# Sum of squares on VectorE, root taken on columns, and x loaded a second time by token for the attention average

**Trace summary.** One profiled execution on the slowest core, in us unless ns is written; L12 is line 12 of the kernel. 1 busy time (PEld: TensorE's weight loads), 2 busy tenths in 40 slices (PEclk: granted clock), 3 DMA queues, 4 the chain that ended last, 5 costly groups with the idle time before them and its releaser, 6 DMA issues.

```text
span 447.7 us, 6799 instructions; the slowest of 8 cores (439.0 to 447.7 us)
## 1 busy us (share of the span) xinstructions
PE 418.2 (93%) x2302; PEld 283.5 (63%) x2302; DVE 252.8 (56%) x456; ACT 171.4 (38%) x245; POOL 22.6 (5%) x73
## 2 busy tenths in 40 slices
PE   3759999999999999999999999998999999999962
PEld 1223554555458899977679988988988544545320
DVE  0343246799998974787866335465011477676503
ACT  3500144969676672446431012110100558272200
POOL 2321000000000000000010000000000000000000
PEclk9968999999999999999999999999999599999997
DMA  8999999743545989999999665588899489999990
GB/s 197 313 337 329 325 327 330 274 151 137 200 165 196 281 284 285 318 322 341 337 342 320 258 220 173 190 261 269 277 332 311 148 274 310 341 335 340 342 307 29
DMA packets 17549, 121.19 MB, mean 271 GB/s; under 512 B 1955, under 2 KB 2467, under 8 KB 3181
## 3 DMA queue, kind: packets, MB, share of 16 engines
q1 hardware_dynamic: 14061, 95.60, 65.2%
q0 software_dynamic: 3456, 25.17, 16.7%
HBM read 120.50 MB, written 0.26 MB: 270 GB/s over the span
## 4 chain that ended last, share of the span: by engine, by line
PE 86%; DMA 10%; DVE 1%; SPq 1%; issue 1%; ACT 1%; DVEq 0%; ACTq 0%
PE ps L1218 21%; PE ps L1301 16%; PE ps L1426 6%; PE ps L1397 6%; DMA w_late<-w_down 6%; PE ps L1530 5%; DMA w_ring<-w_ada 4%; PE ps L1488 4%; PE ps L1490 4%; PE ps L1489 4%; PE ps L1309 4%; PE ps L1385 3%; PE ps L1263 2%; PE ps L1249 1%; PE ps L1278 1%; PE ps L1275 1%
## 5 line engine op out<-in xcount | busy, mean ns | idle before, releaser
L856 DVE SCALAR_TENSOR_TENSOR acc<-ada_w,c_pad,acc 128x512 f32<-128x512 f32 x84 | 63.0, 750 | 8.4 <-DVE acc L856 0.5
L1301 PE MATMUL ps<-h_t,w_ring 128*128 128x512 f32 x128 | 56.4, 593 | 0.0
L1301 PEld LDWEIGHTS ps<-h_t,w_ring 128*128 128x128 f32 x128 | 23.7, 190 | 26.8 <-issue 26.8
L1218 PEld LDWEIGHTS ps<-h_t,w_ring 128*128 128x128 f32 x288 | 32.6, 192 | 0.5 <-issue 0.5
L1218 PE MATMUL ps<-h_t,w_ring 128*128 128x96 f32 x288 | 32.8, 275 | 0.0
L1397 PE MATMUL ps<-qw,h_t 128*128 128x264 f32 x128 | 29.7, 387 | 0.0
L1426 PE MATMUL ps<-p_t,h_nat 128*128 128x264 f32 x128 | 28.9, 387 | 0.0
L1426 PEld LDWEIGHTS ps<-p_t,h_nat 128*128 128x128 f32 x128 | 24.2, 190 | 4.8 <-issue 0.8
L1490 PE MATMUL ps<-w_lo,h_split 128*66 128x512 f32 x68 | 26.7, 393 | 0.0
L1397 PEld LDWEIGHTS ps<-qw,h_t 128*128 128x128 f32 x128 | 24.0, 190 | 4.1
L442 DVE TENSOR_TENSOR w_lo<-w_ring,gf_hi 128x2048 fp32r<-128x2048 f32 x9 | 20.3, 2289 | 10.5 <-ACT gf_hi L434 10.5
(11 more groups left out here) (230 smaller groups left out, 667.8 us busy)
## 6 DMA issues: line engine op xcount, KB each, us to landing
ada_w<-w_ada POOLq DMA_DIRECT2D x24, 1024.0 KB, 7.8
w_ring<-w_uf SPq DMA_DIRECT2D x9, 1024.0 KB, 9.2
w_ring<-w_gf SPq DMA_DIRECT2D x9, 1024.0 KB, 12.0
w_ring<-w_down SPq DMA_DIRECT2D x9, 1024.0 KB, 23.2
w_ring<-w_ada SPq DMA_DIRECT2D x8, 1024.0 KB, 22.7
w_ring<-w_mg SPq DMA_DIRECT2D x8, 1024.0 KB, 16.1
w_ring<-w_xr SPq DMA_DIRECT2D x5, 1024.0 KB, 34.3
w_ring<-w_gr SPq DMA_DIRECT2D x5, 1024.0 KB, 5.6
```

The costliest lines, as they stand in the source:

```text
L856: ve.scalar_tensor_tensor(a, w[:, j], c_pad[:, k, 0:1], a, ALU.mult, ALU.add).then_inc(ada_part, 1)
L1218: ins = te.matmul(ps[:, bank, col:col + W], weight(name, tile0 + k), rhs(k), start=k == 0, stop=k == k_tiles - 1)
L1301: ins = te.matmul(ps[:, bank, :], weight("xr", KD * t + k), rhs(k), start=k == 0, stop=k == KD - 1)
```

**Timings so far.**

| | before |
|---|---|
| median of 3 runs | 445.76 us |
| the profiled execution, its own time | 449.25 us |
| its span on the slowest core | 447.7 us (cores: 439.0 to 447.7) |
| TensorE busy with matmuls | 418.2 us (93%) |
| VectorE / ScalarE busy | 252.8 us (56%) / 171.4 us (38%) |
| DMA | 121.19 MB, mean 271 GB/s |
| TensorE busy from 80 to 240 us | 159.98 of 160 us |
| TensorE busy from 0 to 32 us | 17.82 of 32 us |

**Task.**

```python
def rmsnorm(x, g):
    y = x * rsqrt(mean(x * x, axis=-1) + RMS_EPS)
    return y * g
def modulate(h, shift, scale):
    return h * (1 + scale) + shift

mod = silu(c) @ w_ada + b_ada                      # shift1, scale1, gate1, shift2, scale2, gate2
h = modulate(rmsnorm(x, g_norm1), shift1, scale1)  # 512 x 1024
xr, gr, q, k, v, fl, mg = split(h @ w_in)
hr = rg_lru(causal_dwconv(xr), ...)                # 10 tiles of 128 channels, a scan over the tokens
y_rnn = gelu(gr) * hr
y_attn = forgetting_attention(q, k, v, log_sigmoid(fl + b))
merged = sigmoid(mg_r) * (y_rnn @ w_proj_rnn) + sigmoid(mg_a) * (y_attn @ w_proj_attn)
x = x + gate1 * (merged @ w_out)
# then the ConvFFN with its own norm, and a final modulated norm
```

**Patch.** It changes four things. The transfer of x moves behind five weight chunks and is cut in eight, each channel block being squared by ScalarE as it lands. The squares of the eight blocks are added on VectorE, and four small matmuls give the sum by token as columns (one number a partition and token block); the root is taken on these 4 columns, spread on a diagonal and broadcast by one matmul (rs_rows). xr 0 and xr 1 are multiplied from x times gain only, and 1/rms and shift are applied to their drained panels. The transposes h_tr with their copies go; x is loaded once more by token (x_nat, 2 MB), 1/rms multiplies the probabilities as p_t is drained (now on VectorE), and gain and shift are applied as the average pv is drained.

```diff
-    o = [("ss1", 0, "D")]
-    o += [("ada_rows", 2, "A"), ("ada", 2, "D"), ("ada_rows", 3, "A"), ("ada", 3, "D"), ("xr", 0, "A"),
-          ("ada_rows", 0, "D"), ("ada_rows", 1, "D"), ("xr", 1, "A"), ("ada", 0, "D"), ("ada", 1, "D"),
-          ("shift_xr", 0, "D")]
+    o = [("ada_rows", 2, "A"), ("ada", 2, "D"), ("ada_rows", 3, "A"), ("ada", 3, "D"),
+         ("xr", 0, "A"), ("ss1", 0, "D"), ("xr", 1, "A"), ("rs_rows", 0, "A"), ("ada_rows", 0, "A"), ("ada_rows", 1, "A"),
+         ("ada", 0, "D"), ("ada", 1, "D"), ("shift_xr", 0, "D")]
...
-        if 1 <= t <= 2 * NB:
-            o += [("h_tr", t - 1, "A")]
...
         def _(sp):
-            for n in range(4):
-                sp.dma_start(x_t[:, 2 * n:2 * n + 2], x_in[:, 2 * n:2 * n + 2]).then_inc(x_loaded[n], 16)
             for n, (name, c) in enumerate(STREAM):
+                if n == N_ADA1 + 1:
+                    for k in range(KD):
+                        sp.dma_start(x_t[:, k], x_in[:, k]).then_inc(x_loaded[k], 16)
...
+                if (name, c) == ("gr", 1):
+                    wait_panel(sp, "xr", XR_EARLY - 1)
+                    sp.wait_ge(h_act, KD // 2)
+                    sp.wait_ge(h_dve, KD // 2)
+                    sp.dma_start(x_nat[:, :, :], x_nat_in).then_inc(nat_loaded, 16)
...
         VectorE, the start:
-            b = wait_panel(ve, "ss1", 0)
-            ve.tensor_scalar(ms1[:, :], ps[:, b, :], 1.0 / D, EPS, ALU.mult, ALU.add).then_inc(dve_drained, 1)
-            rsqrt(ms1[:, :], rs1[:, :], newton1[:, :], root1)
...
+            def scale_x(k):
+                ve.wait_ge(sq1_done, k + 1)
+                ve.tensor_scalar(x_t[:, k], x_t[:, k], gs1[:, k:k + 1], None, ALU.mult).then_inc(xg_done, 1)
+            def add_squares(k):
+                ve.wait_ge(sq1_done, k + 1)
+                if k > 1:
+                    ve.wait_ge(ss_step, k - 1)
+                ve.tensor_tensor(h_t[:, 0], h_t[:, 0], h_t[:, k], ALU.add).then_inc(ss_step, 1)
+            scale_x(0)
+            for n in range(1, 4):
+                scale_x(2 * n - 1)
+                add_squares(n)
+                scale_x(2 * n)
+            scale_x(KD - 1)
+            for k in range(4, KD):
+                add_squares(k)
+            b = wait_panel(ve, "ss1", 0)
+            ve.tensor_scalar(ms_cols, three(ps[:, b, 0:NB * W], NB)[:, :, 0], 1.0 / D, EPS, ALU.mult, ALU.add)\
+                .then_inc(dve_drained, 1)
+            rsqrt(ms_cols, rs_cols, newton_cols, root1)
+            ve.tensor_tensor(rs_diag[:, :, :], ident[:, :].unsqueeze(1).broadcast_to([P, NB, P]),
+                             rs_cols.unsqueeze(2).broadcast_to([P, NB, P]), ALU.mult).then_inc(diag_done, 1)
+            wait_drained(ve, "rs_rows", 0)
             for k in range(KD):
-                ve.scalar_tensor_tensor(x_t[:, k], x_t[:, k], gs1[:, k:k + 1], rs1[:, :], ALU.mult, ALU.mult)\
-                    .then_inc(xg_done, 1)
-            ada_rows(0)
-            ada_rows(1)
+                ve.tensor_tensor(h_t[:, k], x_t[:, k], rs1[:, :], ALU.mult).then_inc(hx_done, 1)
             ada_bias(0)
             ada_bias(1)
             wait_drained(ve, "ada", 1)
             for k in range(1, KD, 2):
-                ve.tensor_scalar(h_t[:, k], x_t[:, k], mod[:, M_SH1 + k:M_SH1 + k + 1], None, ALU.add).then_inc(h_dve, 1)
+                ve.wait_ge(hx_done, k + 1)
+                ve.tensor_scalar(h_t[:, k], h_t[:, k], mod[:, M_SH1 + k:M_SH1 + k + 1], None, ALU.add).then_inc(h_dve, 1)
+            for t in range(XR_EARLY):
+                wait_drained(ve, "xr", t)
+                ve.tensor_tensor(xr[t % 2][:, :], xr[t % 2][:, :], rs1[:, :], ALU.mult).then_inc(xr_scaled, 1)
...
         VectorE, the attention (before, ScalarE copied p_t, and both engines copied pv unchanged):
+            def scale_p(h):
+                b = wait_panel(ve, "p_t", h)
+                ve.tensor_tensor(p_t[:, :, Q * h:Q * h + Q], three(ps[:, b, 0:NB * Q], NB),
+                                 rs_cols.unsqueeze(2).broadcast_to([P, NB, Q]), ALU.mult).then_inc(dve_drained, 1)
...
+                ve.tensor_scalar(pv[half][:, k], ps[:, b, 0:HQ], gs1[:, k:k + 1], mod[:, M_SH1 + k:M_SH1 + k + 1],
+                                 ALU.mult, ALU.add).then_inc(dve_drained, 1)
...
         TensorE:
-                sum_of_squares("ss1", lambda k: h_t[:, k], T, lambda k: te.wait_ge(sq1_done, k // 2 + 1))
+                te.wait_ge(ss_step, KD - 1)
+                for kb in range(NB):
+                    ins = te.matmul(ps[:, bank, W * kb:W * kb + W], h_t[:, 0, P * kb:P * kb + P], ones[:, 0:W],
+                                    start=True, stop=True)
+            def run_rs_rows(_):
+                te.matmul(ps[:, bank, :], ones[:, :], rs_diag[:, :, :], start=True, stop=True).then_inc(panel_done, 1)
...
                     ins = te.matmul(ps[:, bank, :], weight("xr", KD * t + k), rhs(k), start=k == 0, stop=k == KD - 1)
+                    if (t, k) == (1, 3):
+                        run_ss1()
...
-                    ins = te.matmul(ps[:, bank, 0:HQ], h_nat[:, kb, P * k:P * k + P], p_t[:, kb, HQ * half:HQ * half + HQ],
+                    ins = te.matmul(ps[:, bank, 0:HQ], x_nat[:, kb, P * k:P * k + P], p_t[:, kb, HQ * half:HQ * half + HQ],
```

More of the change, by code:

```diff
@@ L137, in panel_order @@
     o += [("s", h, "D") for h in range(HH)]
-    o += [("s_t", NB, "D"), ("s_t", NB + 1, "D"), ("p_t", 0, "A"), ("p_t", 1, "A"), ("s_t", NB + 2, "D"),
-          ("pr", 0, "D"), ("s_t", NB + 3, "D"), ("p_t", 2, "A"), ("p_t", 3, "A"), ("pr", 1, "D")]
+    o += [("s_t", NB, "D"), ("s_t", NB + 1, "D"), ("p_t", 0, "D"), ("p_t", 1, "D"), ("s_t", NB + 2, "D"),
+          ("pr", 0, "D"), ("s_t", NB + 3, "D"), ("p_t", 2, "D"), ("p_t", 3, "D"), ("pr", 1, "D")]
     o += [("s", h, "D") for h in range(HH, H)]
@@ L142, in panel_order @@
     o += [("pv", n, "AD"[n % 2]) for n in range(KD)]
-    o += [("p_t", h, "A") for h in range(HH, H)]
+    o += [("p_t", h, "D") for h in range(HH, H)]
     o += [("o", 0, "A")]
@@ L216, in build_program @@
     x_own_in = dram("x_own", [P, KD, Q])
+    x_nat_in = dram("x_nat", [P, NB, D])
     vec_in = dram("vec", [P, V_END])
@@ L243, in build_program @@
         x_t = at("x_t_sb", 16.125, [P, KD, T])
-        h_nat = at("h_nat", 16.125, [P, NB, D])
+        x_nat = at("x_nat_sb", 16.125, [P, NB, D])
         xr = [at(f"xr{n}", 32.25 + 2 * n, [P, T]) for n in range(2)]
@@ L252, in build_program @@
         ev = [at(f"ev{n}", 62.25 + 2 * n, [P, T]) for n in range(2)]
-        ms1, rs1, newton1 = (at(n, kb, [P, T]) for n, kb in (("ms1", 54.25), ("rs1", 56.25), ("newton1", 58.25)))
+        rs_diag, rs1 = at("rs_diag", 54.25, [P, NB, P]), at("rs1", 56.25, [P, T])
         qw = at("qw", 32.25, [P, KD, H * Q])
@@ L323, in build_program @@
         mod = at("mod", 131, [P, KD + W])
-        small = at("small", 131.5, [P, 304])
+        small = at("small", 131.5, [P, 316])
         row_const = at("row_const", 205.75, [8, T])
@@ L338, in cols @@
             taken += n
-            assert taken <= 304
+            assert taken <= 316
             return small[0:rows, taken - n:taken]
         shift_xr = cols(XR_EARLY)
+        ms_cols, rs_cols, newton_cols = (cols(NB) for _ in range(3))
         csig, gs1, gs2 = (cols(KD) for _ in range(3))
@@ L357, in build_program @@
         ada_loaded = [sem(f"ada_loaded{n}") for n in range(ADA_RING)]
-        x_loaded = [sem(f"x_loaded{n}") for n in range(4)]
+        x_loaded = [sem(f"x_loaded{n}") for n in range(KD)]
         vec_loaded, fgate_loaded, lru_loaded = sem("vec_loaded"), sem("fgate_loaded"), sem("lru_loaded")
-        mask_loaded, own_loaded = sem("mask_loaded"), sem("own_loaded")
+        mask_loaded, own_loaded, nat_loaded = sem("mask_loaded"), sem("own_loaded"), sem("nat_loaded")
         out_stored = [sem(f"out_stored{n}") for n in range(2)]
@@ L372, in build_program @@
         ada_part = sem("ada_part")
-        xr_shifted = sem("xr_shifted")
+        xr_scaled, diag_done, ss_step = sem("xr_scaled"), sem("diag_done"), sem("ss_step")
+        xr_shifted, xc_started, hx_done = sem("xr_shifted"), sem("xc_started"), sem("hx_done")
         gs2_done, gain_done = sem("gs2_done"), sem("gain_done")
@@ L578, in _ @@
             ae.activation(csig, vec[:, V_C:V_C + KD], ACT.Sigmoid).then_inc(csig_done, 1)
-            for n in range(4):
-                ae.wait_ge(x_loaded[n], 16)
-                ae.activation(h_t[:, 2 * n:2 * n + 2], x_t[:, 2 * n:2 * n + 2], ACT.Square).then_inc(sq1_done, 1)
             ae.wait_ge(lam_step, 1)
             ae.activation(lam_e, lam_a, ACT.Exp).then_inc(lam_exp, 1)
-            wait_drained(ae, "ss1", 0)
-            ae.activation(rs1[:, :], ms1[:, :], ACT.Sqrt).then_inc(root1, 1)
+            ae.wait_ge(consts, 3)
+            ae.activation(rs3, ones[:, 0:1], ACT.Sqrt)
             for n in (2, 3):
@@ L589, in _, with copy_out, start_xc, shift_early @@
```

(88 more changed lines are left out.)

**Outcome.** Faster: a run takes 1.6% less time than it did.

The changed kernel takes 438.47 us (median of 4 runs, 438.12 to 438.86) against 445.63 us for the kernel before in the same comparison: a ratio of 0.9841, 95% interval 0.9824 to 0.9858, or 7.2 us less. The profiled execution took 438.40 us, with a span of 436.6 us on its slowest core. That of the kernel before had taken 449.25 us, 3.6 us above the median, so its spans must not be subtracted from these: they would give 11.1 us.

A forecast was written before the change was run, and what follows sets the result against it. The prediction took TensorE to bound the kernel where the change acts. From 445.8 us it took 3.5 for the start and 3.5 for the transposes, giving 438.8 us, range 435.8 to 442.8.

The forecast's parts named there:

- the start: Up to xr 2: with x behind the weights, xr 2 starts at about 54.7 us, not 58.25; 3.5 us gained.
- the transposes: In the tiles: eight panels of 0.44 us each leave TensorE's chain, their copies having been hidden; 3.5 us gained.
- The weights of scale1 come first: At the start: these weights land some 6.5 us earlier, at about 19.9 us, and xr 0 starts near 26.
- the wait for VectorE ahead of shift_xr: Before xr 2: VectorE multiplies eight blocks by 1/rms, 0.69 us each, before adding shift1's bias; 1.5 us of wait.
- added matmuls: TensorE at the start: about 0.9 us for the sums by token and 0.9 for the broadcast, 1.8 together.
- waits for the blocks of x: At xr 0: scaled blocks land about every 0.8 us, as fast as TensorE takes them, so no cost was counted.
- What was said to cost nothing: In the tiles: VectorE's load, the second load of x, moving p_t and scaling pv; nothing taken off the gain.
- the queue on VectorE: Start, tiles and attention average: VectorE becomes the bound, giving back 3.5, 3.5 and 3 us: 449 us; slower, chance 0.08.
- The second load of x: In the tiles: it falls where DMA runs at 183 GB/s, half busy, and costs nothing.
- The drains moved to VectorE: At attention: moving p_t and scaling pv stay behind TensorE's work, with no cost counted.

The follow-up runs named there:

- the attention half alone: Kernel before with no transposes, x loaded again by token, 1/rms on the probabilities, gain and shift on the average, old start: 445.58 us (0.9986).

**Why the prediction was right in its time, and which term it mis-sized.**

The forecast was 438.8 us, between 435.8 and 442.8; measured were 438.47 us, from 445.63. The main cause of the 7.2 us has two parts, both on TensorE's path, the start and the transposes. The kernel with the change to the start alone, its transposes left in, took 440.74 us, 4.9 us less than before (give or take 0.9); the transposes take 3.5 us of TensorE's time, of which the times show 2.1.

- **The weights of scale1 come first.** The forecast let these weights land near 19.9 us and xr 0, the first product of x, start near 26 us. It started at 25.2 as the mean of the cores, 31.6 before. With only the load of x put back in front it started at 30.3 us, and xr 2, the first of the full tiles, started 3.7 us later. This step held in its size. The forecast had not seen that another wait would end last: on seven of eight cores it is now the first block of x, landed at 23.62 us on the slowest core, where the weights of scale1 were there by 18.88.
- **But the order pays only with the new arithmetic.** With x late and the old sum and 512-wide root, xr 0 started at 42.3 us: the reciprocal alone took 3.37 us on VectorE, the sum on TensorE 8.7. The change takes the root off this path by scaling xr 0 and xr 1 after the product. Even with x loaded first the root was close to being the limit: in the run with the attention half alone, whose start is the old one, it ended last ahead of xr 0 on three of eight cores. Adding the squares on VectorE matters too: put back on TensorE, as columns, they took 7.12 us in place of 0.86 and moved the start of xr 2 by 6.1 us.
- **The term that was mis-sized is the wait for VectorE ahead of shift_xr.** Forecast were 1.5 us of wait, beside 1.8 us of added matmuls (with the rest of that sum 54.8 us for the start of xr 2, written as 54.7). The matmuls measured 0.86 and 0.87 us. The wait did not come: the eight products with 1/rms took 4.91 us in all, as they follow each other every 0.61 us and not every 0.69, and ended at 48.09 us, 0.2 us after TensorE's own work at 47.92. Shift_xr began 0.45 us after that work, 0.42 before the change. Two more things cancel on the slowest cores: xr 0 and half of xr 1 now lose 1.8 us to waits for the blocks of x (12.13 us for 24 passes, which take 10.35 at the pace of xr 2), a term that the forecast put at nothing, and xr 0 lost 2.0 us to a lower clock before. So xr 2 starts 4.9 us earlier as the mean of the cores, and not the 3.5 of the sum.
- **The transposes.** Forecast were 3.5 us, and TensorE's ten tiles became shorter by 3.5 us on every core (98.4 to 94.9 us). Between the time with the start alone (0.9888 of the kernel before) and that of the whole change (0.9841) lie 2.1 us, plus or minus 1.2. Read so, the term was too large by about as much as that of the start was too small, and the sum came out this close by luck. But the split is not known better than to about 1 us: the mean span of a core, in place of the slowest core's time, was 441.1 us before, 437.4 with the start alone and 434.7 with the whole change, which makes 3.7 and 2.7 us of the two parts. What takes the rest of the 3.5 us is open. It is not a longer tail: from the gr panels, the products behind the ten tiles, to the end the mean core took 286.8 us in the changed kernel and 287.2 with the start alone, and only 0.2 us more up to the output projection. That stretch moved within each trace by 2 to 7 us from core to core, at two places: the FFN's start, which took 21.5 us at full clock and up to 24.7 at a lower one, and TensorE's waits for the last weights, 1.3 to 4.7 us in all.
- **What was said to cost nothing cost nothing that shows.** VectorE is busy 18.37 of 20 us in the tiles with TensorE at 20.00, so the queue on VectorE, by which the forecast saw the kernel slower at 449 us, did not bind. The second load of x is waited for nowhere. The drains moved to VectorE shift one wait: before the product with Wv of the second half of the heads it is 0.56 us of a two-operation drain in place of 0.44.
- **The gap between trace and time.** The two profiled executions differ by 11.1 us in span. The start of the one before was late by chance: the attention half alone, with the same code up to xr 0, reached it at 30.3 us, not 31.6. Its tail was longer too, 288.5 us from the gr panels to the end as the mean of the cores against 284.9 there. That is why the time is taken from the runs and only the durations from the trace. It also means that of the 4.9 us by which xr 2 starts earlier about one may be chance, though the times give 4.9 too.

**What to carry to other kernels.**

When a transfer is put behind another, first ask what stands between its landing and the first product. A factor that is constant along the contracted dimension can be applied to the product afterwards, and that took it off the path here. Put a reduction whose result is one number a row onto columns before the root: the reciprocal went from 3.35 to 0.18 us. And count banks when panels are added or removed: one panel more made TensorE wait 2.3 us on a bank that was drained late. With the 0.9 us of the panel's own matmuls, and 1.7 us at a lower clock on half of the cores, this hid the whole gain of half of the change.

**What the runs showed of the hardware.**

A short pause of TensorE is paid twice. The busy times of the kernel before by stage, on its slowest core (span, PE, PEld, DVE, ACT, POOL, clock, DMA share, GB/s):

```profile
22.00:28.00 6.00, 3.69 (x24) 1.32 (x24) 3.64 (x5) 0.00 (x0) 2.71 (x8) 0.84 1.03 328
28.00:33.00 5.00, 2.58 (x13) 2.03 (x10) 1.44 (x4) 0.60 (x1) 0.00 (x0) 0.50 0.96 342
33.00:38.00 5.00, 5.00 (x8) 2.04 (x9) 4.28 (x7) 0.00 (x0) 0.00 (x0) 0.66 1.01 336
38.00:44.00 6.00, 6.00 (x33) 2.14 (x35) 0.35 (x1) 0.00 (x0) 1.12 (x2) 1.00 1.02 336
```

and those of the changed kernel, on its slowest core:

```profile
22.00:28.00 6.00, 4.60 (x12) 2.75 (x12) 2.76 (x8) 3.08 (x6) 0.00 (x0) 1.00 0.98 319
28.00:33.00 5.00, 5.00 (x12) 2.19 (x12) 4.71 (x9) 1.81 (x4) 0.00 (x0) 1.00 1.01 342
```

and on its core 0:

```profile
26.00:28.00 2.00, 2.00 (x3) 0.97 (x4) 2.00 (x5) 1.47 (x3) 0.00 (x0) 0.50 1.04 386
```

Before, TensorE idled for 4.7 of the 11 us from 22 to 33. The granted clock fell to 0.50 (1.2 GHz) from 28 to 33 us and was 0.66 from 33 to 38, as xr 0 began, and xr 0 took 8.87 us where the same 16 passes take 6.90 at 2.4 GHz. The Trainium skill, "TensorE: Matmul & The Clock Gate", section "What's actually happening", says that the throttled rate is the default and activity releases it; the trace agrees, 0.50 with the pauses and 1.00 after xr 0's first half. The changed kernel does not escape this: its slowest core reads 1.00, but six of the eight read 0.50 to 0.64 from 26 to 28 us. And a 1.00 ahead of the first fall is to be checked by durations: on the slowest core the eight 96-column matmuls at 21.67 us took 2.00 us at a reading of 1.00, and on core 0 the same took 1.10.

The time of the tail differs from core to core and from execution to execution. With the attention half alone six of eight cores ran from the out projection to the FFN at 1.00 and took 21.5 us for it; seven of eight cores of the kernel before had 0.84 to 0.88 there and took 23.5 to 24.7. So a difference of 2 us between two single executions of this kernel need not be the effect of a change.
